# Top-k masks in attention's first heads, neighbour steps in PSUM, and the first MLP chunk's buffers

## The edit

Blocks 6 and 7 (`LATE`) are no longer masked before attention but in steps 8 to 15 of it, one of four instructions a step, in other scratch (`EQ`, `RUN`). The fifth instruction of every block goes to ScalarE, which scales the {0, 1} choice. The integer steps that form the threshold's neighbour keep their temporaries in bank 3. The two tiles of the first MLP chunk are taken from the pool `mlp` in place of `big`.

```diff
--- before.py
+++ after.py
@@ -156,6 +156,8 @@
         s_p_out = ctx.enter_context(nc.semaphore("p_out"))
         s_c_out = ctx.enter_context(nc.semaphore("c_out"))
         s_sq = ctx.enter_context(nc.semaphore("sq"))
+        s_chosen = ctx.enter_context(nc.semaphore("chosen"))
+        s_mask = ctx.enter_context(nc.semaphore("mask"))
         s_cand = ctx.enter_context(nc.semaphore("cand"))
         s_sign = ctx.enter_context(nc.semaphore("sign"))
         s_rb_out = ctx.enter_context(nc.semaphore("rb_out"))
@@ -328,6 +330,8 @@
         assert B1_END <= tail
         TBS = range(2, NT)
         ON_ACT = (NT - 4, NT - 3)
+        LATE = (NT - 2, NT - 1)
+        EQ, RUN = fl(4096, 1024), fl(5120, 1024)
         sc_at = [0, 0]
         for tb in range(2, NT):
             sc_at.append(sc_at[-1] + (0 if tb == 2 else tb * P))
@@ -638,11 +642,11 @@
                                                x_tok(l)[:, half * 4 + j, k * P:(k + 1) * P], ident)
                     ins.then_inc(s_gemm, mark(s_gemm, "hx", l, half, kp))
 
-            def first_gemm(l, name, keys):
+            def first_gemm(l, name, keys, pool="big"):
 
                 pe.wait_ge(s_w_split, when(s_w_split, CHUNK_AT[(l if l < LAYERS else 2, name)]))
                 w = chunk(l if l < LAYERS else 2, name, KT)
-                g = [take(pe, "big", *key) for key in keys]
+                g = [take(pe, pool, *key) for key in keys]
 
                 def part(ct, half):
                     for k in range(KT):
@@ -1082,7 +1086,7 @@
                     ins.then_inc(s_gemm, mark(s_gemm, "y", 2, t))
 
             out_tokens(2, (("o0", "o1"), ("o2", "o3")), Y2, first_two, lambda t: None)
-            first_gemm(3, "up0", [("up", 0, 0), ("up", 0, 1)])
+            first_gemm(3, "up0", [("up", 0, 0), ("up", 0, 1)], "mlp")
             def seven_products(j):
 
                 b11, b21, b22 = [x[:, 0:4, 0:512] for x in hT], [x[:, 4:8, 0:512] for x in hT], [x[:, 4:8, 512:1024] for x in hT]
@@ -1340,6 +1344,13 @@
                     act.wait_ge(s_conv_act, when(s_conv_act, "ln_y", l, c, 1))
                     act.activation(LN_T[0][:, c, :], ACTED[:, c, :], ACT.Copy).then_inc(s_conv_act, mark(s_conv_act, "ln_hi", l, c))
 
+                def mask(tb):
+                    act.wait_ge(s_chosen, when(s_chosen, l, tb))
+                    act.activation(score[tb], score[tb], ACT.Copy, scale=NEG, bias=-NEG).then_inc(s_mask, mark(s_mask, l, tb))
+
+                for tb in TBS:
+                    if tb not in LATE:
+                        mask(tb)
                 for n in range(4):
                     act.wait_ge(s_conv_dve, when(s_conv_dve, "yc", l, n))
                     act.activation(ht_hi[:, n, :], GC[n], ACT.Copy).then_inc(s_conv_act, mark(s_conv_act, "yc_hi", l, n))
@@ -1358,6 +1369,8 @@
 
                 queries(0)
                 for i in range(n + 8):
+                    if i in (16, 20):
+                        mask(LATE[(i - 16) // 4])
                     if 8 <= i and steps[i - 8][1] == NH - 1:
                         tb = steps[i - 8][0]
                         act.wait_ge(s_gemm, when(s_gemm, "yt", l, tb))
@@ -1556,7 +1569,7 @@
                     for n in range(2):
                         if j:
                             act.wait_ge(s_rs_lo, when(s_rs_lo, j - 1, n))
-                        evac(RT[n], ACT.Relu, "up", j, n, pool="mlp" if j else "big")
+                        evac(RT[n], ACT.Relu, "up", j, n, pool="mlp")
                         square_hi(j, n)
                     if j + 1 in STRASSEN:
                         sums_high(j + 1)
@@ -1895,21 +1908,22 @@
                         conv_shift()
 
                 def next_up():
-                    up, lo, hi = [smalli[:, 24 + 8 * i:24 + 8 * i + a1 - a0] for i in range(3)]
+                    up, lo, hi = [bank[3].bitcast(I32)[:, 16 + 8 * i:16 + 8 * i + a1 - a0] for i in range(3)]
+                    found, carry = [smalli[:, 24 + 8 * i:24 + 8 * i + a1 - a0] for i in range(2)]
                     fa = f_end[:, a0:a1]
-                    found = smalli[:, 48:56]
-                    step(dve.tensor_scalar(found[:, 0:a1 - a0], cnt[:, a0:a1], TOPK - 0.5, None, ALU.is_ge))
+                    step(dve.tensor_scalar(found, cnt[:, a0:a1], TOPK - 0.5, None, ALU.is_ge))
                     step(dve.tensor_scalar(up, fa, 31, None, ALU.arith_shift_right))
                     step(dve.tensor_scalar(up, up, 2.0, 1.0, ALU.mult, ALU.add))
-                    step(dve.tensor_tensor(up, up, found[:, 0:a1 - a0], ALU.mult))
+                    step(dve.tensor_tensor(carry, up, found, ALU.mult))
                     step(dve.tensor_scalar(lo, fa, 0xFFFF, None, ALU.bitwise_and))
-                    step(dve.tensor_tensor(lo, lo, up, ALU.add))
+                    step(dve.tensor_tensor(lo, lo, carry, ALU.add))
                     step(dve.tensor_scalar(hi, fa, 16, None, ALU.arith_shift_right))
-                    step(dve.tensor_scalar(up, lo, 16, None, ALU.arith_shift_right))
-                    step(dve.tensor_tensor(hi, hi, up, ALU.add))
+                    step(dve.tensor_scalar(carry, lo, 16, None, ALU.arith_shift_right))
+                    step(dve.tensor_tensor(hi, hi, carry, ALU.add))
                     step(dve.tensor_scalar(hi, hi, 16, None, ALU.logical_shift_left))
-                    step(dve.tensor_scalar(lo, lo, 0xFFFF, None, ALU.bitwise_and))
-                    step(dve.tensor_tensor(fa, hi, lo, ALU.bitwise_or))
+                    step(dve.tensor_scalar(carry, lo, 0xFFFF, None, ALU.bitwise_and))
+                    step(dve.tensor_tensor(fa, hi, carry, ALU.bitwise_or))
+                    freed_by_step("search", l)
 
                 def at_least_f():
                     keep = smalli[:, 24:24 + a1 - a0]
@@ -1935,7 +1949,6 @@
                     step(dve.copy_predicated(f[:, 0:a0], hit[:, 0:a0], cand[:, 0:a0]))
                 sign_counts(0)
                 dve.tensor_copy(f_end, f).then_inc(s_found, mark(s_found, l))
-                freed(s_found, "search", l)
                 dve.wait_ge(s_found, when(s_found, l))
 
                 beside(31)
@@ -1946,16 +1959,26 @@
                 at_least_f()
                 count(thr_f, ALU.is_gt, ON_ACT)
                 step(dve.tensor_scalar(s_(S_KEEP, nb), cnt, -1.0, TOPK + 0.5, ALU.mult, ALU.add))
+                def choose(tb, n, eq, run):
+                    j = tb - TBS[0]
+                    N = (tb + 1) * P
+                    thr = f_end[:, j:j + 1].bitcast(F32)
+                    eq, run = eq[:, 0:N], run[:, 0:N]
+                    if n == 0:
+                        step(dve.tensor_scalar(eq, score[tb], thr, None, ALU.is_equal))
+                    elif n == 1:
+                        step(dve.tensor_tensor_scan(run, eq, eq, 0.0, ALU.add, ALU.max))
+                    elif n == 2:
+                        step(dve.scalar_tensor_tensor(eq, run, s_(S_KEEP + j), eq, ALU.is_le, ALU.mult))
+                    else:
+                        dve.scalar_tensor_tensor(score[tb], score[tb], thr, eq, ALU.is_gt, ALU.add).then_inc(s_chosen, mark(s_chosen, l, tb))
+                        dve.wait_ge(s_chosen, when(s_chosen, l, tb))
+
                 for j, tb in enumerate(TBS):
-                    N = (tb + 1) * P
                     beside(32 + j)
-                    thr = f_end[:, j:j + 1].bitcast(F32)
-                    eq, run = PB[0][:, 0:N], PB[1][:, 0:N]
-                    step(dve.tensor_scalar(eq, score[tb], thr, None, ALU.is_equal))
-                    step(dve.tensor_tensor_scan(run, eq, eq, 0.0, ALU.add, ALU.max))
-                    step(dve.scalar_tensor_tensor(eq, run, s_(S_KEEP + j), eq, ALU.is_le, ALU.mult))
-                    step(dve.scalar_tensor_tensor(eq, score[tb], thr, eq, ALU.is_gt, ALU.add))
-                    step(dve.tensor_scalar(score[tb], eq, -1.0, NEG, ALU.add, ALU.mult))
+                    if tb not in LATE:
+                        for n in range(4):
+                            choose(tb, n, PB[0], PB[1])
                 for n in range(4):
                     split_normed(n)
                 for n in range(4):
@@ -1985,6 +2008,8 @@
                         freed(s_ya_lo, "yt", l, tb)
                     if 3 <= i < 7:
                         gated_low(i - 3)
+                    if 8 <= i < 16:
+                        choose(LATE[(i - 8) // 4], (i - 8) % 4, EQ, RUN)
                     if 2 <= i < n + 2 and steps[i - 2][0] >= 4:
                         turned_lo(*steps[i - 2], 0)
                     if i < n:
@@ -1993,6 +2018,8 @@
                         dve.wait_ge(s_gemm, when(s_gemm, "lg", l, tb, h))
                         if i >= 2:
                             dve.wait_ge(s_turn, when(s_turn, "all", l, *steps[i - 2]))
+                        if h == 0 and tb in TBS:
+                            dve.wait_ge(s_mask, when(s_mask, l, tb))
```

## The program it belongs to

```python
def block_fn(args):                       # one block of 128 queries
    ...
    s_raw = jnp.einsum("bthd,bsd->bths", qi_b, k_idx_f)
    score = jnp.einsum("bth,bths->bts", w_b, jax.nn.relu(s_raw))
    score = jnp.where(causal[None], score, -jnp.inf)
    _, sel = lax.top_k(score, k_top)      # k_top = 256, ties by lower index
    kv_sel = jax.vmap(lambda kv_b, i_b: kv_b[i_b])(kv, sel)
    logits = jnp.einsum("bthc,btkc->bthk", q_b, kv_sel) * (KV_LORA ** -0.5)
    ...
    probs = jax.nn.softmax(jnp.where(valid, logits, -jnp.inf), axis=-1)
    return jnp.einsum("bthk,btkc->bthc", probs, kv_sel)
...
h = rms_norm(x, norm_mlp[l])
x = x + jnp.square(jax.nn.relu(h @ w_up[l])) @ w_down[l]
```

## Baseline

| | |
|---|---|
| median of 3 runs | 3220.06 us (3217.91 to 3221.72) |
| the profiled execution | 3213.01 us, span 3211.2 us |
| busy TensorE / VectorE / ScalarE / GpSimd | 93% / 58% / 35% / 32% |
| the four mask instructions of block 6, layer 0 (L1954 to L1957, 128x896) | 1.46, 2.31, 1.32, 1.38 us |
| the same of block 7 (128x1024) | 1.52, 3.13, 2.01, 2.07 us |
| the steps of block 1 in attention, layer 0 | 553.6 to 570.8 us |
| TensorE in 2580 to 2590 us | 1.33 us busy, granted clock 0.50 |
| GpSimd's split of the weights of the MLP's chunk 2 | ends at 2626.3 us |

### Profiler output for the unedited kernel

How to read it: one execution, slowest core, us unless ns; L and a number is a source line. 1 busy time by engine, 2 the same in 40 slices (tenths; PEclk the granted TensorE clock), 3 DMA queues, 4 the chain that set the end, 5 groups by cost and what they waited for, 6 DMA issues and landing times.

```text
span 3211.2 us, 48340 instructions
## 1 busy us (share of the span) xinstructions
PE 2987.5 (93%) x19618; PEld 1860.2 (58%) x19842; DVE 1873.5 (58%) x3077; ACT 1109.2 (35%) x1972; POOL 1035.1 (32%) x1000
## 2 busy tenths in 40 slices
PE   7979987999979978989999999999999979999998
PEld 7439865884439657864555555555655434444444
DVE  2575796763589986644365365365264375555556
ACT  2353544662366635643222222222122221111112
POOL 2301365000512570002512412422321335555552
PEclk9998998999989989999999999999999989999999
DMA  6413232002201330021111101101102101111111
GB/s 243 138 59 106 83 122 83 15 22 99 89 14 44 120 127 28 17 85 73 66 40 40 53 27 40 53 27 40 53 27 92 40 27 53 53 53 53 53 53 73
DMA packets 49165, 207.13 MB, mean 65 GB/s; under 512 B 4488, under 2 KB 9776, under 8 KB 32304
## 3 DMA queue, kind: packets, MB, share of 16 engines
q1 hardware_dynamic: 42288, 195.63, 17.6%
q10 hardware_dynamic: 6656, 8.39, 0.9%
HBM read 187.22 MB, written 16.79 MB: 64 GB/s over the span
## 4 chain that ended last, share of the span: by engine, by line
PE 78%; DVE 14%; ACT 3%; issue 3%; POOL 1%; DMA 0%; SPq 0%; DVEq 0%; ACTq 0%; POOLq 0%
PE big L276 17%; PE big L277 16%; PE big L275 16%; PE banks L275 5%; PE banks L277 5%; PE banks L276 5%; PE banks L1052 3%; DVE arena L1771 2%; PE banks L911 2%; DVE arena L1996 1%; PE big L587 1%; PE banks L587 1%; DVE arena L2160 1%; DVE arena L2105 1%; DVE arena L1976 1%
## 5 line engine op out<-in xcount | busy, mean ns | idle before, releaser
L557 POOL TENSOR_TENSOR w_lo<-stage,w_hi 128x512 bf16<-128x512 f32 x464 | 598.7, 1322 | 397.7 <-ACT w_hi L1239 397.1
L550 POOL CAST w_hi<-stage 128x512 bf16<-128x512 f32 x376 | 245.6, 695 | 1422.0 <-PE big L277 1227.3
L275 PE MATMUL big<-ht_hi,w_hi 128*128 128x512 bf16 x1168 | 443.2, 379 | 28.2 <-ACT arena L1413 16.4
L276 PE MATMUL big<-ht_lo,w_hi 128*128 128x512 bf16 x1193 | 452.6, 379 | 4.3 <-DVE ht_lo L1669 1.8
L277 PE MATMUL big<-ht_hi,w_lo 128*128 128x512 bf16 x1194 | 453.0, 379 | 1.2
L275 PE MATMUL big<-w_hi,ht_hi 128*128 128x256 bf16 (+1 forms) x1272 | 382.1, 300 | 18.0 <-POOL w_lo L557 9.0
L276 PE MATMUL big<-w_lo,ht_hi 128*128 128x256 bf16 (+1 forms) x1274 | 383.1, 301 | 4.0 <-issue 3.7
L277 PE MATMUL big<-w_hi,ht_lo 128*128 128x256 bf16 (+1 forms) x1276 | 383.1, 300 | 0.3
L275 PEld LDWEIGHTS big<-ht_hi,w_hi 128*128 128x128 bf16 x1216 | 120.8, 99 | 169.4 <-issue 29.0
L1784 DVE TENSOR_SCALAR_CACHE_REDUCE arena<-arena,smalli 128x512 bf16<-128x512 f32 (+5 forms) x268 | 206.7, 827 | 2.4
L277 PEld LDWEIGHTS big<-ht_hi,w_lo 128*128 128x128 bf16 x1216 | 119.0, 98 | 143.9 <-issue 0.7
(11 more groups left out here) (360 smaller groups left out, 6570.3 us busy)
## 6 DMA issues: line engine op xcount, KB each, us to landing
stage<-in_w SPq DMA_DIRECT2D x130, 1024.0 KB, 4.8
arena<-in_w_ada SPq DMA_DIRECT2D x48, 512.0 KB, 4.0
arena<-in_x SPq DMA_DIRECT2D x16, 512.0 KB, 7.5
xs<-arena SPq DMA_DIRECT2D x16, 512.0 KB, 2.6
arena<-xs SPq DMA_DIRECT2D x16, 512.0 KB, 9.1
gt<-arena ACTq DMA_DIRECT2D x16, 256.0 KB, 2.7
arena<-gt ACTq DMA_DIRECT2D x16, 256.0 KB, 2.7
out_x<-arena SPq DMA_DIRECT2D x8, 512.0 KB, 2.6
```

The costliest lines, as they stand in the source:

```text
L275: pe.matmul(out, ah, bh, start=start, stop=False)
L276: pe.matmul(out, ah, bl, start=False, stop=False)
L550: pool.tensor_copy(w_hi[:, n % RING, c0:c1], stage[:, n % RAW_RING, c0:c1]).then_inc(s_w_hi_split, mark(s_w_hi_split, n, q))
L557: ins = pool.tensor_tensor(w_lo[:, n % RING, c0:c1], stage[:, n % RAW_RING, c0:c1], w_hi[:, n % RING, c0:c1], ALU.subtract)
```

## Forecast, written ahead of the run

VectorE's mask work was taken to matter only where TensorE's pw2 waits for it last. Terms -1.8 + 16.5 - 5.2 + 4 gave +13.5 us; likeliest was put at +10, 3230 us, range 3220 to 3240.

## On the chip

Slower: a run takes 0.67% more time than it did.

| | before | after |
|---|---|---|
| median of 9 runs | 3220.01 us (3213.80 to 3222.93) | 3239.44 us (3227.16 to 3253.01) |
| ratio, 95% interval | | 1.0067 (1.0053 to 1.0082): slower |
| profiled execution, span | 3213.01, 3211.2 us | 3227.16, 3225.3 us |
| busy TensorE / VectorE / ScalarE / GpSimd | 93 / 58 / 35 / 32% | 93 / 57 / 35 / 31% |

The kernel became 19.4 us slower by the medians. Two things in the first rows ask for a reason: the runs now spread over 26 us in place of 9, and the profiled execution is the fastest of its nine, 12 us under their median. The spread alone says little: in later rounds the kernel before spread over 15 to 22 us in 17 to 29 runs. The profiled execution of the kernel before lies 7 us under its own median, so the two spans differ by 14.1 of the 19.4 us, and what slows the median run need not be in the profile at all.

A forecast was written before the change was run, and what follows sets the result against it.

The forecast's parts named there:

- the choice of the two widest blocks among the heads: Attention, second block's heads: eight moved VectorE instructions take 11 to 12 us, about 3 hide; some 8 us a layer, 16 in all.
- Masks out of VectorE's queue: Ahead of attention's heads: VectorE answers ScalarE's first bf16 copy sooner, worth about 1.7 us in layer 0, 0.1 in layer 1.
- First MLP chunk: MLP start: up1 no longer waits 16.4 us for up0's buffers, but TensorE waits again later; about 5.2 us stay won.
- The down tiles' turn: MLP down chunks: 6.5 us in 7 waits go, seven waits of about 1.5 us each come; plus 4 us.
- Neighbour steps in the bank: Integer steps forming the threshold's neighbour, temporaries in bank 3: nothing on the path.
- that shading: Likeliest result put at +10 us instead of the summed +13.5, as the heads may hide more of the mask work.

## Afterwards

### Why the direction was right and the size only half

The prediction was 3230 us, slower by 10; measured were 3239.44, slower by 19.4.

- **The main cause: the choice of the two widest blocks among the heads.** Forecast: 8 us a layer, 16 in all, since the steps of block 1 are 17 us long and VectorE idle for only 6 of them. Right: attention grew by 7.5 and 7.6 us in the profile. The one move, taken back in a kernel otherwise the same, is worth 17.0 us (3231.61 against 3214.65 us, both with a gap after each GpSimd instruction and no stall of VectorE in their profiles). Of this, some 15 us lie in attention itself. In the profile of the changed kernel another 2.4 and 2.5 us lie behind the last heads, where TensorE's granted clock was lower (0.96 against 0.99 in layer 1). The eight instructions took 10.6 us, near the estimate of 11 to 12. The mechanism was right as well: ScalarE's exponentials waited 14.6 us for VectorE's maxima in that stretch, where it was 5.4 before.
- **The step that failed: the sum had no term for VectorE standing still behind GpSimd, ahead of attention.** The prediction read the mask instructions' durations there as fixed, and called all that lay before attention a gain. In four kernels that hold most of the change, one mask instruction of VectorE took 17.8 to 18.6 us, in one layer or both, until GpSimd's unbroken row of splits was over, and the convolution's low half came 10 to 11 us later. One of the four had the choice ahead of attention, so it is not the choice's place that brings the stall. With a gap after each GpSimd instruction the changed kernel took 3231.61 us in place of 3239.44, while the same gaps left the kernel before where it was (3220.52 against 3220.08 us): some 8 us of the 19.4, from two rounds in which the kernel before took 3220.01 and 3220.08 us. The gaps also shift the two engines in time, and the runs do not part the one from the other. The 8 us hold the wait and the clock that went with it (0.960 to 0.963 in the slower runs, 0.963 to 0.967 with gaps). The changed kernel's own profile does not hold the stall, being the fastest of nine runs; that seven of them, at 3238.77 us and above, held it and the two at 3227 and 3228 did not is inferred from the gap of 11 us between them, and from the medians with and without gaps.
- **Masks out of VectorE's queue: -1.8 us forecast, -6.2 in the profile** (-3.3 and -2.9). Mis-sized: it gave layer 1 only 0.1 us, since there VectorE was not late in the one profile at hand. Its masks ended just 0.4 us ahead of ScalarE's copy, and in the five other layers profiled with all masks made there by VectorE, it was the last. Taking the scalings away also lets GpSimd finish a split 0.9 us sooner, for which TensorE waits, and TensorE's granted clock behind it was 0.92 to 0.93 in place of 0.84. With the scaling on ScalarE and the steps in the bank alone the kernel was 10.2 us faster than before (0.9964, 0.9953 to 0.9976); 5.9 us of it lie ahead of the low halves, the rest is not explained.
- **First MLP chunk: of the wait of 16.4 us, 5.2 were to be won.** The profile gives 5.1, but not by the way described. TensorE did not fill four buffers and wait for VectorE's first addition: it did two down tiles, and waited 9.8 us for up1's own banks. The split of the second chunk's weights, by which the 5.2 were reckoned, ended at 2641.4 us; TensorE came at 2642.2 and did not wait for it. So another wait set the time, within 1 us of the one forecast, and the size held by luck.
- **The down tiles' turn: +4 us forecast, +3.4 in the profile.** Seven waits of 9.8 us in all took the place of seven of 6.5, as reckoned. With the tiles alone the kernel was within noise (0.9992, 0.9981 to 1.0002).
- **Neighbour steps in the bank: nothing on the path.** Not tried by themselves, so the 10.2 us above may hold a part of theirs.
- The terms of the prediction added up to +13.5 us; it gave +10, as the heads might hide more. They did not, and that shading had no row behind it: moved to steps where TensorE is 94% busy, the choice still cost 6.0 us a layer.

The balance: masks and tiles without the choice -5.9 us (3214.65 against 3220.52), the choice among the heads +17.0, and the remainder of the 19.4, which went with the gaps after GpSimd's instructions, +8.3.

### What to carry to other kernels

Work moved into a software-pipelined loop is paid by the engine that each iteration waits for, even where another engine is 94% busy; count how much idle time that engine has in the very steps, and do not hope for more. When an engine shares something with another that runs in long unbroken rows, a duration from one profile is one draw: look for single instructions that last ten times their length, in several profiles. A profile that is the fastest of its runs cannot explain their median.

### What the runs showed of the hardware

VectorE can stand still while one GpSimd instruction after another goes by. A compare of 640 elements and a scan with both inputs in SBUF each met GpSimd's row of casts and subtractions; most such meetings cost one instruction of GpSimd (the compare 1.25 us in the kernel after, the scan 2.33), but six in four profiles lasted 17.8 to 18.6 us, behind up to twenty GpSimd instructions, and ended with the row. The Trainium skill, in "SBUF — State Buffer", section "Who interferes with whom", says that VectorE in a two-port mode, or with two SBUF inputs against a GpSimd instruction that reads SBUF, blocks fully until the other one's instruction has finished. By the same section of the Trainium skill the compare which also writes its sum does not take part. These traces agree on which forms are hit (the summing one took 0.84 and 0.85 us, begun 0.14 and 0.50 us into a subtraction), but the block was a whole row and not one instruction, and the measurement decides. With a wait of GpSimd for its own last instruction, 0.09 us a piece, no such stall is in any of three profiles. What in the phase of the two engines decides between the two outcomes was not found: the compare was caught when it began 0.13 and 0.18 us into a subtraction and not at 0.26; the scan of 640 elements at 0.6 to 1.4, while a scan of 1024 that began at 0.6 took 3.1 us.
